# Odd mixer: eight feature products move from GpSimd to VectorE, and the GLA norm's matmuls stand between the score blocks

### Which function is being tuned?

```python
def rwkv7_mixer(p, mu, w0, wB, a0, aB, gB, k_k, k_a, r_k, ln_g, ln_b):
    r, k, v, wd, ad, gd = split_cols(token_shift(p, mu), RK_SIZES)
    w_raw = -jax.nn.softplus(-(w0 + jnp.tanh(wd) @ wB)) - 0.5
    decay = jnp.exp(-jnp.exp(w_raw))
    a = jax.nn.sigmoid(a0 + ad @ aB)
    g = jax.nn.sigmoid(gd) @ gB
    kk = heads(k * k_k)
    kk = kk / jnp.maximum(jnp.sqrt(jnp.sum(kk * kk, -1, keepdims=True)), 1e-12)
    k = k * (1.0 + (a - 1.0) * k_a)
    def step(state, inp):                       # one token after the other
        r_t, w_t, k_t, v_t, kk_t, a_t = inp
        sa = jnp.einsum('bhij,bhj->bhi', state, -kk_t)
        state = (state * w_t[:, :, None, :] + sa[..., None] * (kk_t * a_t)[:, :, None, :]
                 + v_t[..., None] * k_t[:, :, None, :])
        return state, jnp.einsum('bhij,bhj->bhi', state, r_t)
    ...

def gla_mixer(q, k, v, gd, og, gB, gb, norm_g):
    ...                                         # o: gated linear attention
    return head_norm(o, norm_g, None, GLA_NORM_EPS) * jax.nn.silu(og)
```

### Which lines change?

In rwkv_features the two products of each tile that GpSimd did, r with CE and KD with CP, are done by VectorE, in its function factors; GpSimd has nothing left to do in the stage. In rwkv_solve the matmuls for the mean (centre) and the mean square of the GLA norm stood behind all four score blocks; now centre(b) and mean_square(b - 1) stand behind block b. The two memsets of T stand ahead of VectorE's mask operations instead of behind them. The diff, whole:

```diff
--- before.py
+++ after.py
@@ -1992,10 +1992,12 @@
                         dve.tensor_tensor(BI[:, k, :], KD[:, k, :], A[:, k, :], ALU.mult).then_inc(h_ready.sem, 1)
 
                     def factors(k):
-                        key, ci = RK[:, 4 + k, :], CI[:, k, :]
+                        r, key, ci = RK[:, k, :], RK[:, 4 + k, :], CI[:, k, :]
                         dve.wait_ge(decay_ready.sem, decay_ready.at(k + 1))
+                        dve.tensor_tensor(r, r, CE[:, k % 2, :], ALU.mult).then_inc(r_scaled.sem, 1)
                         dve.tensor_tensor(key, key, ci, ALU.mult)
                         dve.wait_ge(h_ready.sem, h_ready.at(k + 1))
+                        dve.tensor_tensor(KD[:, k, :], KD[:, k, :], CP[:, k, :], ALU.mult).then_inc(rest_ready.sem, 1)
                         dve.tensor_tensor(BI[:, k, :], BI[:, k, :], ci, ALU.mult)
 
                     dve.wait_ge(loads_done, loads.at(32))
@@ -2010,15 +2012,6 @@
                             bonus(k - 2)
                     dve.wait_ge(loads_done, loads.at(64))
 
-                @block.gpsimd
-                def _(pool):
-                    for k in range(4):
-                        r = RK[:, k, :]
-                        pool.wait_ge(product_ready.sem, product_ready.at(k + 1))
-                        pool.wait_ge(decay_ready.sem, decay_ready.at(k + 1))
-                        pool.tensor_tensor(r, r, CE[:, k % 2, :], ALU.mult).then_inc(r_scaled.sem, 1)
-                        pool.wait_ge(h_ready.sem, h_ready.at(k + 1))
-                        pool.tensor_tensor(KD[:, k, :], KD[:, k, :], CP[:, k, :], ALU.mult).then_inc(rest_ready.sem, 1)
             loads.advance(64)
             end_stage(rows_ready=1, gates_ready=4, psum_ready=4, square_ready=4, square_used=4, product_ready=4,
                       attended=4, h_ready=4, scale_ready=8, scaled=4, frame_ready=4, decay_ready=4, r_scaled=4, rest_ready=4, dve_chain=4 * 5, act_chain=4 * 2)
@@ -2036,6 +2029,17 @@
                 @block.tensor
                 def _(pe):
 
+                    def centre(h):
+                        pe.wait_ge(centred.sem, centred.at(h - 1))
+                        pe.matmul(bank[4 + h % 2][:, :], const["centre_p"], OG[:, h, :], start=True, stop=True)\
+                            .then_inc(mean_ready.sem, 1)
+
+                    def mean_square(h):
+                        pe.wait_ge(square_ready.sem, square_ready.at(h + 1))
+                        pe.wait_ge(scale_ready.sem, scale_ready.at(2 * h - 2))
+                        pe.matmul(bank[6 + h % 2][:, :], const["mean_p"], sq[:, h % 2, :], start=True, stop=True)\
+                            .then_inc(square_used.sem, 1)
+
                     for b in range(NB):
                         tok = slice(b * P, (b + 1) * P)
                         pe.wait_ge(masked.sem, masked.at(2 * b - 2))
@@ -2046,16 +2050,10 @@
                                                start=True, stop=True)
                                 if k == 3:
                                     mm.then_inc(score_ready.sem, 1)
-                    for h in range(H4 + 1):
-                        if h < H4:
-                            pe.wait_ge(centred.sem, centred.at(h - 1))
-                            pe.matmul(bank[4 + h % 2][:, :], const["centre_p"], OG[:, h, :], start=True, stop=True)\
-                                .then_inc(mean_ready.sem, 1)
-                        if h:
-                            pe.wait_ge(square_ready.sem, square_ready.at(h))
-                            pe.wait_ge(scale_ready.sem, scale_ready.at(2 * h - 4))
-                            pe.matmul(bank[6 + (h - 1) % 2][:, :], const["mean_p"], sq[:, (h - 1) % 2, :], start=True, stop=True)\
-                                .then_inc(square_used.sem, 1)
+                        centre(b)
+                        if b:
+                            mean_square(b - 1)
+                    mean_square(H4 - 1)
                     pe.wait_ge(masked.sem, masked.at(2 * NB))
                     warm(pe, 0, 27)
 
@@ -2105,6 +2103,9 @@
                 @block.vector
                 def _(dve):
                     ch = Chain(dve, dve_chain)
+                    ch.add(dve.memset(T[:, :, :], 0.0))
+                    ch.wait()
+                    ch.add(dve.memset(T[:, :, :].rearrange("p s t -> p (s t)")[:, 0::C + 1], 1.0))
                     for g in range(2 * NB):
                         dve.wait_ge(score_ready.sem, score_ready.at(g + 1))
                         for c in range(4):
@@ -2113,9 +2114,6 @@
                             ins = dve.tensor_tensor(LT[p, 4 * g:4 * g + 4, :], src,
                                                     low[p, :].unsqueeze(1).broadcast_to([C, 4, C]), ALU.mult)
                         ins.then_inc(masked.sem, 1)
-                    ch.add(dve.memset(T[:, :, :], 0.0))
-                    ch.wait()
-                    ch.add(dve.memset(T[:, :, :].rearrange("p s t -> p (s t)")[:, 0::C + 1], 1.0))
                     dve.wait_ge(masked.sem, masked.at(2 * NB))
                     ch.add(dve.transpose(LS[:, :, :], LT[:, :, :].rearrange("p h s -> p s h")))
                     ch.wait()
```

### What does the profiler show before the change?

The page is one execution under the profiler, slowest core; times in us unless marked ns, Lnnn a source line. Parts: engine busy times, 40 slices in busy tenths (PEclk is TensorE's granted clock), DMA queues, the critical chain, the costliest instruction groups (busy, mean ns, idle before and its releaser), DMA issues. The chain is left out here.

```text
span 3905.2 us, 46147 instructions
## 1 busy us (share of the span) xinstructions
PE 3680.2 (94%) x18324; PEld 2992.0 (77%) x18324; DVE 1712.0 (44%) x2060; ACT 1369.7 (35%) x1828; POOL 624.7 (16%) x519
## 2 busy tenths in 40 slices
PE   8999987999999999887999989998999899989998
PEld 6888865888888887465888868786888787867886
DVE  2224564322422244753422344555663435547642
ACT  2223533422332243422422243345343423454432
POOL 2112002210311030130311140003111210022110
PEclk9999998999999999887999999999999999999999
DMA  3222211222222222000222233312222323222222
GB/s 140 97 84 88 92 54 65 76 97 88 95 97 97 89 98 87 18 1 23 76 97 87 91 123 104 113 65 97 97 97 87 118 98 119 79 100 81 97 92 81
DMA packets 62088, 340.09 MB, mean 87 GB/s; under 512 B 7024, under 2 KB 11520, under 8 KB 32768
## 3 DMA queue, kind: packets, MB, share of 16 engines
q1 hardware_dynamic: 61952, 338.19, 24.6%
HBM read 331.87 MB, written 6.29 MB: 87 GB/s over the span
## 5 line engine op out<-in xcount | busy, mean ns | idle before, releaser
L390 PE MATMUL bank<-x_hi,w_hi 128*128 128x512 f32 (+1 forms) x3360 | 1326.5, 395 | 107.3 <-POOL x_lo L2479 48.2
L391 PE MATMUL bank<-x_lo,w_hi 128*128 128x512 f32 (+1 forms) x3360 | 1313.0, 391 | 0.0
L392 PE MATMUL bank<-x_hi,w_lo 128*128 128x512 f32 (+1 forms) x3360 | 1312.2, 391 | 0.0
L354 DVE TENSOR_TENSOR w_lo<-raw,w_hi 128x2048 fp32r<-128x2048 f32 (+2 forms) x316 | 666.7, 2110 | 911.4 <-ACT w_hi L349 896.7
L390 PEld LDWEIGHTS bank<-x_hi,w_hi 128*128 128x128 f32 x3360 | 638.7, 190 | 266.5 <-issue 99.7
L349 ACT ACTIVATE w_hi<-raw 128x2048 fp32r<-128x2048 f32 (+2 forms) x311 | 538.9, 1733 | 715.2 <-PE bank L392 709.7
L392 PEld LDWEIGHTS bank<-x_hi,w_lo 128*128 128x128 f32 x3360 | 638.4, 190 | 132.6
L391 PEld LDWEIGHTS bank<-x_lo,w_hi 128*128 128x128 f32 x3360 | 639.1, 190 | 128.9 <-issue 1.0
L390 PE MATMUL bank<-f_g_hi,w_hi 128*128 128x512 f32 (+1 forms) x770 | 288.2, 374 | 0.0
L392 PE MATMUL bank<-f_g_hi,w_lo 128*128 128x512 f32 (+1 forms) x770 | 285.6, 371 | 0.0
L391 PE MATMUL bank<-f_g_lo,w_hi 128*128 128x512 f32 (+1 forms) x770 | 285.6, 371 | 0.0
(11 more groups left out here) (443 smaller groups left out, 3988.3 us busy)
## 6 DMA issues: line engine op xcount, KB each, us to landing
raw<-in_weights SPq DMA_DIRECT2D x222, 1024.0 KB, 4.8
raw<-in_weights SPq DMA_DIRECT2D x96, 704.0 KB, 4.1
raw<-in_weights SPq DMA_DIRECT2D x8, 768.0 KB, 4.2
x_kept<-X SPq DMA_DIRECT2D x2, 2048.0 KB, 10.9
X<-x_kept SPq DMA_DIRECT2D x2, 2048.0 KB, 10.0
work<-in_rpb SPq DMA_DIRECT2D x12, 256.0 KB, 5.1
stats<-in_rpb SPq DMA_DIRECT2D x12, 256.0 KB, 5.3
X<-in_x SPq DMA_DIRECT2D x8, 256.0 KB, 6.2
```

The source lines that it names most:

```text
L354: dve.tensor_tensor(w_lo[:, s, 0:size], raw[:, s, 0:size], w_hi[:, s, 0:size].bitcast(F32), ALU.subtract).then_inc(lo_ready.sem, 1)
L390: pe.matmul(out, wh[:, w], hi(k), start=first and n == 0, stop=False, skip_group_check=not group)
L391: pe.matmul(out, wh[:, w], lo(k), start=False, stop=False, skip_group_check=not group)
L392: mm = pe.matmul(out, wl[:, w], hi(k), start=False, stop=last and n == len(kts) - 1, skip_group_check=not group)
```

### How fast was the old version?

| | |
|---|---|
| time, median of 3 (lowest to highest) | 3907.61 us (3906.08 to 3911.87) |
| the profiled execution: its time, its span | 3906.92 us, 3905.2 us |
| mean granted TensorE clock | 0.966 |
| busy: PE, DVE, ACT, POOL | 94%, 44%, 35%, 16% |
| features: VectorE's pass after its first scans, start of its first operation | 1615.65 us |
| features: the last of the 16 warm matmuls ends | 1633.13 us |
| solve: first matmul to the start of the next stage's first | 1636.43 to 1687.77 us |
| granted clock in 1636.4 to 1648.7 us, in 1674 to 1686 us | 0.58, 1.00 |

### Faster or slower?

Run time stayed within half a per cent, down by 0.16%.

The changed kernel took 3900.23 us as the median of 16 runs (3897.2 to 3906.56); the kernel before took 3907.6 us in 16 runs beside them (3901.88 to 3911.87). The ratio is 0.9984, with a 95% interval of 0.9977 to 0.9991: 3.5 to 9.0 us faster, the medians 7.4 us apart, which is 0.19%. The profiled execution of the changed kernel took 3898.65 us, with a span of 3896.9 us. The count behind an x in a row is one of records, and a matmul has two: a score block is eight matmuls, 16 records, and not 16 matmuls as said above.

What follows compares the result with a forecast made beforehand. VectorE was taken to set the end of both stages, with the change touching 72 of 3907 us. The terms -3.0 -1.1 +1.5 -1.5 +1.0 gave -3.1 us, so 3904.5 us, 3899 to 3909.5 in 8 of 10 cases.

Steps and rivals of the forecast that it cites:

- a change within 0.2%: Whole kernel: time within 0.2% of before, chance 0.83; faster by over 0.2% had 0.13, slower 0.04.
- Features, -3.0 us: Features stage: VectorE's 28 products, undisturbed by GpSimd, take some 17.3 us and end near 1633.2 instead of 1636.43; 3.0 us off.
- Memset, -1.1 us: Solve stage: the memset of T and its small companion move into VectorE's wait for the first scores; 1.1 us off.
- Late score blocks, +1.5 us: Solve stage: norm matmuls ahead of score blocks make the third and fourth come late for VectorE's masks; 1.5 us on.
- The inverse, -1.5 us: Solve stage: GpSimd's norm products start some 5 us earlier; two of twelve fall on masks and transpose, undisturbed; 1.5 us off.
- The recurrence, +1.0 us: Recurrence start: the 27 warm matmuls end near 1681, so it starts after a gap, perhaps at half clock; 1 us on.

### Why was the prediction right, and where it was not?

The prediction was 3904.5 us, 3899 to 3909.5, with a change within 0.2% as the likeliest case. Measured were 3900.23 us and 0.16% by the ratio (0.19% by the medians). The time lies inside the range, but near its lower end: 3.1 us of gain were forecast, less than half of the 7.4 us between the medians. The main cause of the gain is that VectorE no longer shares the features stage with GpSimd: with that half of the change alone the kernel took 3902.27 us against 3907.4, ratio 0.9985, and the stage went from 20.78 to 17.93 us. The solve half alone took 3906.35 us, ratio 1.0002, which is no difference.

Four stretches of the timeline are spoken of below: the features, from VectorE's first product (L1990) to the first score matmul; the masks, from there to VectorE's first transpose; the inverse, from there to the first matmul of the recurrence; and the recurrence, up to the first matmul of the output stage. Idle matmuls are those of warm, whose result nobody reads. Of matmuls the trace counts records, two for each.

**Features, -3.0 us: right.** The step was that VectorE's products take up to 1.76 us beside GpSimd's and 0.67 alone, and that 28 undisturbed ones end in 17.3 us. They took 17.53 us, and the stage 17.84, 2.9 less than before. The rows give the same sum: in the kernel before, eight of VectorE's products took 7.7 us more in all than they take alone, 0.96 each, and the eight that VectorE does in addition now follow one another at 0.60 us, 4.8 in all. That it is GpSimd's work as such and no wait for its results was shown by giving GpSimd eight products on scratch again, which nobody waited for: 24.27 us, of which 0.8 us are a wait for ScalarE and 5.6 us VectorE's longer products. "SBUF — State Buffer" in the Trainium skill, section "SBUF: two separate sides", says that VectorE and GpSimd share one pair of ports as an exclusive lock, held for a whole instruction, and that VectorE needs it in operations with two SBUF inputs, against a GpSimd operation that reads SBUF. The trace agrees: in the changed kernel an operation of 128x60 took 1.32 us beside a GpSimd operation of 1.27, nearly the 1.37 that one of 128x256 took in the kernel before, and masks, which read one input from PSUM, were not slowed (2.40 us for eight beside GpSimd, 2.41 without). Nor was a full product with an input from PSUM, L1984 in the kernel before, while GpSimd worked across it:

```profile
1627.87 1.72 POOL L2019 TENSOR_TENSOR odd_arena<-odd_arena 128x512 f32<-128x512 f32 x1
1628.38 0.68 DVE L1984 TENSOR_TENSOR odd_arena<-bank,odd_arena 128x512 f32<-128x512 f32 x1
```

**Memset, -1.1 us: right.** The step was that the memsets of T fit into the time in which VectorE waits for the first scores. With the memsets moved and the norm's matmuls left behind the blocks, the masks took 10.94 us, against 12.29 with neither and the same features stage: 1.35 us.

**Late score blocks, +1.5 us: the mechanism right, the size depends on the clock.** The step was that the norm's matmuls between the blocks make VectorE's masks wait for the third and the fourth block. They cost the masks 0.85 us in the changed kernel. The prediction priced them at half clock, because the masks had a granted clock of 0.58 before: four records, which are two of the norm's matmuls, took 3.73 us there (the 0.9 us of the prediction are those of one record), and a centre with a mean square 1.91 us after. After, the clock there was 1.00; TensorE had been idle for 0.47 us ahead of the first block, and not for 3.31, since VectorE ended the features stage when the idle matmuls did:

```profile
1628.60:1640.40 11.80, 11.23 (x78) 6.21 (x78) 10.06 (x35) 8.39 (x12) 2.21 (x2) 1.00 0.00 0
```

In the three executions with the norm's matmuls between the blocks in which TensorE had been idle for 0.4 to 0.6 us ahead of the stage, the masks took 11.79 to 11.80 us. In the two with GpSimd's products back in the features stage, TensorE had been idle for 3.18 and 8.01 us, the clock in the masks was 0.87 and 0.80, and they took 13.36 and 14.54 us. No run changed the idle time alone. With the norm's matmuls behind the blocks the clock made no difference: 12.30 us at 0.58, 12.29 at 1.00. So this half of the change made the masks depend on the clock.

**The inverse, -1.5 us: right, -1.7.** The step was that GpSimd's operations for the norm begin earlier, each costs VectorE about 1 us, and two of the twelve fall where they do no harm. GpSimd began 9.50 us after the first score matmul instead of 16.96, which is 7.5 us earlier and not the 5 forecast, but no more than two of the twelve left the inverse, for the masks and the transpose. It has ten slowed operations instead of twelve, and took 37.33 us instead of 39.04. With GpSimd's operations cut to 32 columns the 62 operations of the inverse fell from 33.14 to 23.69 us, which is 0.95 us for each of the ten. With TensorE's order put back the inverse was at 39.19 us with twelve.

**The recurrence, +1.0 us: the step that failed.** The prediction had it start behind a gap and at half clock, and lose 1 us by that. It did start so: 6.2 us of gap, and its first 16 records took 2.08 us, where they took 1.16 before. But the stage was 1.3 us shorter (125.67 against 126.98), not 1.0 longer. In the kernel before, 32 records of the same kind some 6 us later took 2.98 us where they took 2.06 after (first the row of before, then that of after):

```profile
1693.88 2.98 PE L2166 MATMUL bank<-odd_arena 64*128 64x128 f32 x32
```

```profile
1684.01 2.06 PE L2164 MATMUL bank<-odd_arena 64*128 64x128 f32 x32
```

The clock falls in this stage in either kernel (mean 0.76 before, 0.74 after); where it falls differs. With six more idle matmuls, which left a gap of 1.3 us, the first 16 records took 1.16 us, ScalarE was 0.84 us ahead some 10 us into the stage, and the stage took 124.90 us. So the start at half clock cost about what was forecast where it stood, but it did not carry to the end: over eight executions the three that began the stage at half clock took 124.37, 125.67 and 127.47 us, the four at full clock 124.80 to 127.78, and one between them 126.43. The 1.3 us are within that spread and are not shown to be work of the change. The term had no sign that could be forecast from one trace.

**The sum.** 2.9, 0.5, 1.7 and 1.3 us make 6.5 before rounding in the four stretches, against 3.1 forecast. The memset and the cheaper late blocks account for 0.9 of the difference (-0.5 for +0.4), the recurrence for 2.3. Without the recurrence 5.2 us were measured against 4.1 forecast, so the mechanisms of the other steps stood, and more than half of the miss is the recurrence. That the time still fell inside the range is owed to the range's width there, and to no working. That the medians are 7.4 us apart and not 6.5 is inside the interval of 3.5 to 9.0 us; a cause beyond that isn't shown.

### What carries over to other kernels?

An operation given to GpSimd to relieve VectorE costs VectorE most of the GpSimd operation, if VectorE reads two SBUF inputs beside it: here 0.7 to 0.96 us for a GpSimd product of 128x512, while VectorE itself does such a product in 0.60 us, and eight products moved back to VectorE made its stage 2.9 us shorter. Where GpSimd must work, put its operations beside VectorE's work on PSUM, which was not slowed here. And work put between blocks on TensorE that another engine waits for should be priced at both clocks, and tried together with the stage ahead of it: here the same masks took 11.79 us behind 0.47 us of idle TensorE and 13.36 us behind 3.18 us.

### What did the runs show of the hardware that was not expected?

How long an operation of VectorE lasts beside one of GpSimd hardly depends on its own size: operations of 128x60 and 128x256 took 1.32 and 1.37 us beside a GpSimd operation of 128x512, and 0.22 and 0.42 alone. GpSimd pays too: 1.72 us for a product before, in the features stage, and 1.27 us in the solve stage beside the masks.

The same first 1590 us of the program took 1588.3 to 1596.5 us in eight executions with unchanged code. Between the shortest profiled here and the kernel before, the 5.0 us are busy time of the same 7278 matmul records, at a mean granted clock of 0.99 and 0.98. A change of 3 us in such a kernel shows in the stretch of one trace, and in the whole only as a median of many runs.
